# Moving weight residuals from VectorE to GpSimd, and rescheduling the modulation steps of one projection

**Profile.** The page is one execution under the profiler, slowest core; times in us unless marked ns, Lnnn a source line. Parts: engine busy times, 40 slices in busy tenths (PEclk is TensorE's granted clock), DMA queues, the critical chain, the costliest instruction groups (busy, mean ns, idle before and its releaser), DMA issues.

```text
span 2206.8 us, 30112 instructions
## 1 busy us (share of the span) xinstructions
PE 2145.2 (97%) x11704; PEld 1651.0 (75%) x11704; DVE 1316.4 (60%) x2648; ACT 886.6 (40%) x1835; POOL 341.5 (15%) x336
## 2 busy tenths in 40 slices
PE   7999999999999999999999999999999999999998
PEld 4978886666547576688776888887778678888886
DVE  3665776765546437777677755662569866433343
ACT  5366424532124105743377322223433853222343
POOL 2200201011100102030200200005533001000254
PEclk9999999999999999999999999999999999999999
DMA  8210330003432553032210555553222004322231
GB/s 329 87 39 21 134 125 20 1 20 120 144 142 77 153 178 85 11 109 96 79 38 2 185 181 185 189 182 110 105 79 85 29 1 162 124 96 96 95 115 67
DMA packets 58267, 225.81 MB, mean 102 GB/s; under 512 B 20478, under 2 KB 21118, under 8 KB 41740
## 3 DMA queue, kind: packets, MB, share of 16 engines
q1 hardware_dynamic: 58124, 223.88, 29.5%
HBM read 221.76 MB, written 2.10 MB: 101 GB/s over the span
## 4 chain that ended last, share of the span: by engine, by line
PE 85%; DVE 7%; ACT 3%; POOL 2%; issue 1%; DMA 1%; SPq 0%; POOLq 0%; DVEq 0%; ACTq 0%
PE PS L86 80%; PE PS L91 5%; POOL WKr L103 1%; DVE ACC L115 1%; ACT WK L98 1%; DVE WK L108 1%; DVE RINGr L103 1%; ACT WK L96 1%; ACT WKr L96 1%; DVE WK L103 1%; DVE X L103 1%; ACT GBr L96 0%; POOL SM L103 0%; DVE WK L115 0%; DVE SM L135 0%
## 5 line engine op out<-in xcount | busy, mean ns | idle before, releaser
L86 PE MATMUL PS<-Hr,RINGr 128*128 128x512 f32 (+1 forms) x1304 | 474.1, 368 | 0.0
L86 PE MATMUL PS<-Hr,GBr 128*128 128x512 f32 (+2 forms) x1396 | 462.9, 382 | 0.3 <-DVE GB L115 0.3
L96 ACT ACTIVATE WK<-PS 128x512 f32<-128x512 f32 (+3 forms) x367 | 186.0, 541 | 391.7 <-PE PS L86 222.5
L103 DVE TENSOR_TENSOR RINGr<-RING,GBr 128x1024 fp32r<-128x1024 f32 (+2 forms) x184 | 223.8, 1257 | 151.6 <-ACT GBr L96 140.4
L86 PEld LDWEIGHTS PS<-Hr,GBr 128*128 128x128 f32 (+1 forms) x1396 | 259.9, 188 | 52.7 <-issue 4.1
L86 PEld LDWEIGHTS PS<-Hr,RINGr 128*128 128x128 f32 x1304 | 244.8, 188 | 41.5
L96 ACT ACTIVATE GBr<-RING 128x1024 fp32r<-128x1024 f32 (+1 forms) x188 | 187.0, 1046 | 189.4 <-PE PS L86 189.4
L86 PE MATMUL PS<-GBr,WKr 128*128 128x512 f32 (+1 forms) x752 | 240.2, 381 | 2.8 <-POOL WKr L103 2.8
L115 DVE SCALAR_TENSOR_TENSOR ACC<-ADA,SM,ACC 128x512 f32<-128x512 f32 x280 | 214.8, 788 | 44.2 <-DMA ADA<-in_l_mod 30.4
L86 PE MATMUL PS<-H,RING 128*128 128x512 f32 (+1 forms) x544 | 204.4, 530 | 1.3 <-DVE GB L115 1.3
L96 ACT ACTIVATE GB<-PS 32x512 f32<-32x512 f32 (+3 forms) x152 | 81.2, 534 | 257.9 <-PE PS L86 256.7
(11 more groups left out here) (238 smaller groups left out, 3332.4 us busy)
## 6 DMA issues: line engine op xcount, KB each, us to landing
ADA<-in_l_mod SPq DMA_DIRECT2D x96, 512.0 KB, 4.1
RING<-in_l_gu SPq DMA_DIRECT2D x44, 1024.0 KB, 4.9
RING<-in_l_wd SPq DMA_DIRECT2D x24, 1024.0 KB, 4.9
RING<-in_ev_in SPq DMA_DIRECT2D x13, 1024.0 KB, 5.6
ADA<-in_od_ada SPq DMA_DIRECT2D x24, 512.0 KB, 3.5
RING<-in_od_in SPq DMA_DIRECT2D x11, 1024.0 KB, 6.6
RING<-in_l_in SPq DMA_DIRECT2D x10, 1024.0 KB, 4.7
RING<-in_l_out SPq DMA_DIRECT2D x8, 1024.0 KB, 4.8
```

The lines of the kernel that those rows point to most:

```text
L86: self.last = self.eng.matmul(out, lhsT, rhs, start=start, stop=stop, skip_group_check=True)
L96: self.last = self.eng.activation(out, in_, func, bias=bias, scale=scale)
L103: self.last = self.eng.tensor_tensor(out, a, b, op)
```

**Old kernel.**

- median of 3 runs: 2209.39 us (2208.58 to 2209.42)
- profiled execution, its own time: 2208.58 us
- its span in the trace: 2206.8 us
- TensorE (PE) busy: 2145.2 us, 97%
- VectorE (DVE) busy: 1316.4 us, 60%
- ScalarE (ACT) busy: 886.6 us, 40%
- GpSimd (POOL) busy: 341.5 us, 15%
- chain that ended last: PE 85%, DVE 7%, ACT 3%, POOL 2%
- residual of half a chunk on DVE, 128x1024, mean: 1257 ns

**Computes.**

```python
def _modulate(x, cond, norm_g, w_ada, b_ada):
    mod = jax.nn.silu(cond) @ w_ada + b_ada
    shift, scale, gate = jnp.split(mod[:, None, :], 3, axis=-1)
    return rmsnorm(x, norm_g) * (1.0 + scale) + shift, gate

def _even_layer(...):
    h, gate = _modulate(x, c, norm_g, w_ada, b_ada)
    hc, gate_c = _modulate(xc, c_ctx[None, :], norm_g, w_ada, b_ada)
    qa, ka, va, qb, kb, vb, g = _split(h @ w_in, EVEN_SPLITS)
    ...
    ya = _window_gqa_sink(qa, ka, va, kac, vac, a_sink)       # attention A
    yb = _sweep_query_blocks(lambda n, qn: _diff_attend(qn, kb_all, vb_all, lam), qb)   # attention B
    y = jnp.concatenate([ya, rmsnorm(yb, b_subln_g) * (1.0 - lam_init)], -1) * jax.nn.silu(g)
    x = x + gate * (y @ w_out)

def _odd_layer(...):
    h, gate = _modulate(x, c, norm_g, w_ada, b_ada)
    cq, ckv, kr, qd, kd, vd, g = _split(h @ w_in, ODD_SPLITS)
    qm, km, vm = _mla_qkv(cq, ckv, kr, ...)                   # q = rmsnorm(cq) @ w_qb, k, v = rmsnorm(ckv) @ w_kvb
    ym = _sweep_query_blocks(lambda n, qn: _softmax_attend(qn, km_all, vm_all), qm)     # attention M
    yd = _neighbourhood_attend(qd, kd, vd, kdc, vdc, rpb)                               # attention N
    x = x + gate * (jnp.concatenate([ym, yd], -1) * jax.nn.silu(g)) @ w_out
```

**Modification.** Four edits. (1) `rest` of chunks 3, 4 and 5 runs on GpSimd, at the start of its part of attention A; before, VectorE did chunk 3 ahead of the rope of ka and chunks 4 and 5 in quarters, one in each of eight turns of attention A. (2) ScalarE rounds chunk 3 a little later, behind its first copies of va. (3) GpSimd's four "whole" additions no longer wait each for the scores of a turn of attention B. (4) The 23 modulation steps of the projection ahead of attention M, before spread as 2, 3, 3 behind cq, ckv, kr and 3 behind each of gates 0 to 4, now stand behind the gates alone, up to 5 or 4 at gates 0 to 6; on VectorE the steps of gates 1 to 3 now stand right behind the gate, ahead of the scaling of cq, the diagonals of ckv and the copies of kn.

```diff
-M_STEPS = {"cq": 2, "ckv": 3, "kr": 3, 0: 3, 1: 3, 2: 3, 3: 3, 4: 3}
+M_STEPS = (5, 4, 4, 4, 4, 4, 4, 0)
...
         def rest_on_pool(i):
             name, j, _ = PLAN[i]
-            return i == 2 or name in ("l1_kv", "l1_q1") or name == "l0_in4" and j == 1
+            return 1 < i < 6 or name in ("l1_kv", "l1_q1") or name == "l0_in4" and j == 1
...
-        QUARTERS_AT = {4: 7, 5: 15}
... (TensorE)
             chunk_done(i)
-            ada(M_STEPS["cq"])
             norm_mod("od", [(1, range(4, 6))], by_h)
...
             fm(i, 8, 0, "ckv", 0, lambda s0: copied("ckv", 0, s0), ALLT, Ht, h_od)
-            ada(M_STEPS["ckv"])
             fm(i, 8, 1, "kr", 0, roped("kr", 0), ALLT, Ht, h_od)
             chunk_done(i)
-            ada(M_STEPS["kr"])
...
                     fm(i, 8, m, "gm", t0 + m, gated("gm", t0 + m), LOC, Ht, h_od)
-                    ada(M_STEPS.get(t0 + m, 0))
+                    ada(M_STEPS[t0 + m])
... (ScalarE)
-            round_chunk(3)
             rope("ka", 0, ALLT)
             close(of_act, "proj A")
             since(act, "proj A")
             for t in VA_TILES[0:2]:
                 copy_out("va", t, 0, 128)
+            round_chunk(3)
... (VectorE)
-            rest(3)
             rope("ka", 0, ALLT)
...
-            def rest_quarter(i, q):
-                split.add(i)
-                w, hi, lo = (v[:, q % 2 * 2:q % 2 * 2 + 2, :] for v in split_views(i)[q // 2])
-                dve.wait_ge(act_value, ("round", i, q // 2))
-                dve.tensor_tensor(lo, w, hi, ALU.subtract).then_inc(dve_value, ("rest", i, q // 2))
-
             def values_a(i):
                 for t in VA_AT.get(i, ()):
                     copy_out("va", t, 0, 128)
-                for chunk in (4, 5):
-                    if 0 <= i - QUARTERS_AT[chunk] < 4:
-                        rest_quarter(chunk, i - QUARTERS_AT[chunk])
...
             def gate_m(t):
                 gate("gm", t, LOC)
-                ada(M_STEPS.get(t, 0))
-
-            ada(M_STEPS["cq"])
+                ada(M_STEPS[t])
+
             for s0, n in ALLT:
                 copy_out("ckv", 0, s0, n)
-            ada(M_STEPS["ckv"])
             diagonal("cq", sqw(0, 0, 512), 512, 256)
             rope("kr", 0, ALLT)
-            ada(M_STEPS["kr"])
-            gate_m(0)
-            gate("gm", 1, LOC)
+            for t in range(2):
+                gate_m(t)
             for k in range(2):
                 dve.wait_ge(copied("cq", k, 0), ("e", "cq", k, 0))
                 dve.wait_ge(pe_product, ("spread", "cq"))
                 dve.scalar_tensor_tensor(cq(k, 0, 512), cq(k, 0, 512), vec("cq_g", k), bank(where["spread", "cq"]),
                                          ALU.mult, ALU.mult).then_inc(dve_value, ("cqn", k))
-            ada(M_STEPS[1])
-            gate("gm", 2, LOC)
+            gate_m(2)
             for z, (a0, a1) in enumerate(((0, 512), (512, 768))):
                 diagonal(("ckv", z), sqw(0, a0, a1), a1 - a0, 128)
-            ada(M_STEPS[2])
...
-            gate("gm", 3, LOC)
+            gate_m(3)
             for m in range(4):
                 for s0, n in ALLT:
                     copy_out("kn", m, s0, n)
-            ada(M_STEPS[3])
... (GpSimd)
             since(pool, "proj A")
+            rest(3)
+            rest(4)
+            rest(5)
             close(of_pool, "att A")
...
-            for at, k in enumerate(ON_POOL, 2):
+            for k in ON_POOL:
                 pool.wait_ge(pe_product, ("p", ("vb", 1), 5, 0))
-                pool.wait_ge(pe_scores, ("scores", "B", at, 0))
                 pool.tensor_tensor(Ht(k), Hh("ev", k, 0, 768), Hl_moved(k, 0, 768), ALU.add)
... (the queue of DMA issues)
-            for loads, tiles in ((1, ("cq", "ckv")), (1, ("kr", 0, 1, 2)), (1, (3,)), (3, (4,)), (2, ())):
+            for loads, tiles in ((2, (0, 1, 2)), (1, (3,)), (3, (4, 5)), (1, (6, 7)), (1, ())):
                 for j in range(loads):
                     load()
                 for t in tiles:
                     ada(M_STEPS[t])
```

More of the change, by code:

```diff
@@ L2194, in gate_m @@
                 tanh_gate("gm", t, LOC)
-                ada(M_STEPS.get(t, 0))
-            for key in ("cq", "ckv", "kr"):
-                ada(M_STEPS[key])
+                ada(M_STEPS[t])
             for t in range(2):
@@ L3484, in gpsimd @@
             rope("kr", 0)
-            for key in ("cq", "ckv", "kr", 0, 1):
-                ada(M_STEPS[key])
+            for t in range(4):
+                ada(M_STEPS[t])
             power(("ckv", 0), n + 1, 4)
             power(("ckv", 1), n + 2, 2)
-            ada(M_STEPS[2])
             for m in range(2):
                 rope("qr", m)
-            ada(M_STEPS[3])
             close(of_pool, "proj M")
-            ada(M_STEPS[4])
+            for t in range(4, 8):
+                ada(M_STEPS[t])
             since(pool, "proj M")
```

**Estimate beforehand.** TensorE, busy for 97% of the span, was taken as the bound. 2209.4 us plus 4 (projection ahead of attention M), 1 (attention A) and 0 (attention B) gave 2214.5 us, range 2208.5 to 2221.

**After the run.** Change in run time: +0.53%.

| | before | after |
|---|---|---|
| median | 2209.4 us (2208.6 to 2214.9, 4 runs) | 2222.7 us (2220.4 to 2225.1, 4 runs) |
| ratio to before | | 1.0053, 95% interval 1.0042 to 1.0065 |
| profiled execution, its own time | 2208.58 us | 2219.36 us |
| its span | 2206.8 us | 2217.6 us |

The account below looks back on a forecast made before the run.

Parts of the forecast that it names:

- The first wait of the projection: Projection ahead of attention M: five steps behind the first gate make TensorE wait about 3.5 us in place of 0.9.
- What follows in the projection: Projection ahead of attention M: scaling of cq, later copies of kn, delayed one or two us; whole stage +4 us.
- Attention A: Residuals of chunks 3, 4, 5 on GpSimd: VectorE loses more than it gains, TensorE waits little; +1 us.
- Attention B: GpSimd's four additions run back to back, moving the holding up of VectorE to earlier turns: 0, give or take 2 us.
- strongest way to the other side: VectorE, freed ahead of the first gate, starts chunks early enough that no wait grows; attention B sheds waits: 2206 us.

**Why the prediction was too low.**

The change made the kernel 13.3 us slower between the medians (ratio 1.0053, 1.0042 to 1.0065), and the main causes are two. With the new order of the modulation steps alone the kernel took 0.29% more (0.18 to 0.39%, 6.4 us), because bursts of modulation chunks that go at the DMA's pace now stand directly ahead of what TensorE waits for (shown by a run for the first burst, read from the rows for the other two). With the residuals moved to GpSimd alone it took 0.21% more (0.12 to 0.30%, 4.6 us), because GpSimd's subtractions stop VectorE in the middle of the softmax. GpSimd's additions in attention B, let loose alone, cost nothing (0.9995). The prediction had the direction, 2214.5 us, and a range to 2221; the measured 2222.7 lies outside.

- **The first wait of the projection: right.** The forecast was that five modulation steps behind the first gate would finish their sum about 3.5 us after TensorE needs it; the trace has 3.24 us (0.88 before). With VectorE taking those five steps ahead of the gate the wait vanished.
- **What follows in the projection: the right places, too small, and a term missing.** "One or two us" were given for the scaling of cq and the copies of kn, 4 us for the stage with a term of 2.6 for the first wait. The first wait grew by 2.4 us, but TensorE also waited 1.59 us, before not at all, for the squares of ckv, which come behind the scaling of cq, and 3.16 us for the copies of kn, in place of one wait of 1.77 just ahead: 3.0 us more. On top came 1.7 us at the lower clock behind the second wait. The stage took 7.3 us longer in the trace.
- **Attention A: this step failed.** The prediction said that VectorE loses more than it is given but "TensorE waits little there: +1 us". The first half came true, but narrowly: six additions of one column, one for each subtraction of GpSimd, took 9.4 us more in sum, against 7.9 us of VectorE's own residuals that were gone. The prediction weighed these sums and not where the stops fell. What counted was the place: two additions of one column, 0.16 us each before, took 2.06 us each and stood in the chain of maxima whose probabilities TensorE waits for. TensorE waited 2.51, 0.94 and 0.55 us more, then lost 1.7 us at the lower clock: 5.7 us in the trace. With chunks 4 and 5 subtracted on VectorE, undivided, the wait of 2.51 us became 0.53 and the kernel was 0.06% over before (-0.03 to 0.15%), with chunk 3 still on GpSimd.
- **Why GpSimd stops VectorE.** In the trace each of the six additions, with its inputs in SBUF, ended within 0.02 us of the end of the GpSimd subtraction beside it, while reduces from PSUM kept 0.41 us. With GpSimd's subtractions left out the additions were back at 0.16 us. The Trainium skill states this ("SBUF — State Buffer", section "Who interferes with whom"): a VectorE instruction with two SBUF inputs and a GpSimd instruction that reads SBUF exclude each other for the whole instruction, and reduces never take part; the trace agrees, with 2.06 us against 0.16.
- **Attention B: right within its margin.** "0, give or take 2 us" was forecast; with GpSimd's additions let loose alone the ratio was 0.9995 (0.9985 to 1.0004), and the trace has 1.3 us won.
- **The clock was not in the sum.** Behind waits of 2.51 and 1.59 us the granted clock averaged 0.57 and 0.60 over 4 us, which is mostly 1.2 in place of 2.4 GHz; each time 1.7 us went. Right behind the waits of 3.24 and 3.16 us it stayed at 1.00. The Trainium skill ("TensorE: Matmul & The Clock Gate", section "What's actually happening") has these two levels, the lower one after idle time; the trace agrees on the levels, and on a fall right behind two of these four waits only. With the residuals moved to GpSimd alone the same wait of 2.51 us was followed by the full clock in the traced execution, so the stretches come in some executions and not in others. Of 31 executions of the changed kernel (2218.6 to 2225.8 us) those with a mean clock of 0.992 took 2224.9 us on average and those with 0.995 took 2221.0. The two profiled spans, 10.8 us apart, are one execution each; the medians are 13.3 apart.

The prediction's strongest way to the other side, chunks started early enough by a VectorE freed ahead of the first gate, could not come about: the steps stood behind that gate in VectorE's own order, and it idled 2.6 us ahead of it.

What stays open: how the loss in the projection divides between the late start and the order ahead of the scaling and the copies. With VectorE's first five steps put ahead of the gate, which mends the late start alone, the kernel took 0.25% more than before, against 0.29% with the new order as it is: nothing that the times resolve. In the one trace of it the stage was 3.8 us over before in place of 7.8, and the next wait, for the squares of ckv, was 2.36 us. A single execution doesn't settle it. The new order of the queue of DMA issues, part of the same edit, was not taken out by itself; inside the first burst the waits for DMA were 2.8 us, 2.3 before. What makes the clock fall behind one wait and not behind another stays open too.

**What to carry to other kernels.**

Moving work from a busy engine to an idle one is priced by the instructions that it stops and by where they stand, not by the sums of busy time: look in the trace for the small operations in the chain that would meet it. Work that goes at the pace of a DMA with few slots was better spread than bunched here, and it should not stand directly ahead of something that the bounding engine waits for; mend one such wait and look for the next before counting the gain. Where TensorE is the bound, add to each new wait the chance of a stretch at the lower clock behind it: waits of 1.59 and 2.51 us brought 1.7 us more each here, those of 3.16 and 3.24 us nothing right behind them.

**What the runs showed of the hardware that was not expected.**

A GpSimd subtraction of 128x1024 holds up a VectorE addition of a single column for as long as the rest of its own run: 0.16 us became 2.06 twice, 1.85 and 1.79 beside chunk 3, and 0.94 and 1.67 beside chunk 4. And TensorE's clock fell behind short waits, in some executions: the wait of 2.38 us in a later attention, in code that the change doesn't touch, was followed by a mean of 0.76 and 0.81 in the two 4 us stretches behind it in one execution (VectorE's first five modulation steps ahead of the gate) and by the full clock in the profile before.
